# Expert loop of a mixture-of-experts block on 96 slots, with padded bias matmuls and a shorter gate

## The diff under test

The transposed tiles and all matmuls of the experts are cut from 128 to 96 columns of the stationary operand, and their outputs to 96 PSUM partitions; the transposes read 96 rows. The selector and the bias tile, until now of 64 rows, get rows 64 to 127: ones in the selector, and in the bias tile 1/64 in the columns of up and 0 elsewhere, so that the bias matmul adds one to up. The clip of up moves by one accordingly. The sigmoid reads PSUM, before the clamp; one VectorE operation then does minimum and product from PSUM; the last one caps the product at 7 x sigmoid(1.702 x 7) and multiplies by up.

```diff
-            g.memset(selbase[:], 0.0).then_inc(sem("c_sel"), 1)
+            g.memset(selbase[:], 1.0).then_inc(sem("c_sel"), 1)
             pool.wait_ge(sem("c_sel"), 1)
+            g.memset(selbase[0:2 * E, :], 0.0).then_inc(sem("c_sel"), 1)
...
+            g.memset(b_hl[2 * E:P, :].bitcast(F32), 0.0).then_inc(sem("bias_padded"), 1)
+            pool.wait_ge(sem("bias_padded"), 1)
+            g.memset(b_hl[2 * E:P, D:2 * D].bitcast(F32), 1.0 / (P - 2 * E)).then_inc(sem("bias_padded"), 1)
...
-                    last = tr(ps[:, 6 + k // 4, (k % 4) * P:(k % 4 + 1) * P], xe[:, k * P:(k + 1) * P])
+                    last = tr(ps[:, 6 + k // 4, (k % 4) * P:(k % 4) * P + SLOTS], xe[0:SLOTS, k * P:(k + 1) * P])
...
-                mm(out, lhsT=hi[:, k, :], rhs=w_hi[:, s % SPL, w], start=False, stop=False)
+                mm(out, lhsT=hi[:, k, 0:SLOTS], rhs=w_hi[:, s % SPL, w], start=False, stop=False)
...
-                    mm(ps[:, j, :], lhsT=sel_g[0:64, :], rhs=b_hl[0:64, j * 512:(j + 1) * 512],
+                    mm(ps[0:SLOTS, j, :], lhsT=sel_g[:, 0:SLOTS], rhs=b_hl[:, j * 512:(j + 1) * 512],
...
-                    mm(ps[:, 4 + j, :], lhsT=sel_d[0:64, :], rhs=b_hl[0:64, (4 + j) * 512:(5 + j) * 512],
+                    mm(ps[0:SLOTS, 4 + j, :], lhsT=sel_d[:, 0:SLOTS], rhs=b_hl[:, (4 + j) * 512:(5 + j) * 512],
...
-                A(xt_hi[:], ps[:, 6:8, :].rearrange("p a (b c) -> p (a b) c", b=4), ACT.Copy).then_inc(sem("xhi_ready"), 1)
+                A(xt_hi[:, :, 0:SLOTS], turned_slots(), ACT.Copy).then_inc(sem("xhi_ready"), 1)
...
-                act.wait_ge(sem("gate_out"), n + 1)
-                A(g_sig[:], g_act[:], ACT.Sigmoid, scale=ALPHA).then_inc(sem("gate_sigmoid"), 1)
+                act.wait_ge(sem("unit_used"), unit_end)
+                act.wait_ge(sem("gate_out"), n)
+                A(g_sig[0:SLOTS, :].rearrange("p (a c) -> p a c", a=2), ps[0:SLOTS, 0:2, :], ACT.Sigmoid,
+                  scale=ALPHA).then_inc(sem("gate_sigmoid"), 1)
...
-                TT(dst[:], ps[:, 6:8, :].rearrange("p a (b c) -> p (a b) c", b=4), src[:].bitcast(F32),
+                TT(dst[:, :, 0:SLOTS], turned_slots(), src[:, :, 0:SLOTS].bitcast(F32),
...
-                TS(two(g_act), ps[:, 0:2, :], LIMIT, None, ALU.min).then_inc(sem("gate_out"), 1)
-                TS(two(u_act), ps[:, 2:4, :], LIMIT, -LIMIT, ALU.min, ALU.max).then_inc(sem("up_out"), 1)
+                TS(halves(u_act), ps[0:SLOTS, 2:4, :], LIMIT + 1.0, 1.0 - LIMIT, ALU.min,
+                   ALU.max).then_inc(sem("up_out"), 1)
...
                 dve.wait_ge(sem("gate_sigmoid"), n + 1)
+                STT(halves(g_act), ps[0:SLOTS, 0:2, :], LIMIT, halves(g_sig), ALU.min, ALU.mult).then_inc(sem("gate_out"), 1)
                 dve.wait_ge(sem("up_out"), n + 1)
-                TT(g_act[:], g_act[:], g_sig[:], ALU.mult).then_inc(sem("gate_silu"), 1)
-                dve.wait_ge(sem("gate_silu"), n + 1)
-                STT(u_act[:], u_act[:], 1.0, g_act[:], ALU.add, ALU.mult).then_inc(sem("h_act_ready"), 1)
+                dve.wait_ge(sem("gate_out"), n + 1)
+                STT(u_act[0:SLOTS, :], g_act[0:SLOTS, :], ACT_CAP, u_act[0:SLOTS, :], ALU.min, ALU.mult).then_inc(sem("h_act_ready"), 1)
```

More of the change, by code:

```diff
@@ L11 @@
+import math
 from contextlib import ExitStack
@@ L51 @@
 ALPHA = 1.702
+ACT_CAP = LIMIT / (1.0 + math.exp(-ALPHA * LIMIT))
 G_CV, G_CG, G_Q, G_F, G_I, G_OG, G_GA, G_GB = range(8)
@@ L264, in lvl, with turned_slots @@
             return t.rearrange("p (b two m) -> p b two m", two=2, m=m)
+        def turned_slots():
+            return ps[:, 6:8, :].rearrange("p a (b c) -> p (a b) c", b=4)[:, :, 0:SLOTS]
         block = ctx.enter_context(nc.Block())
@@ L433, in _ @@
                    allow_small_or_imprecise_dtypes=True)
-            g.memset(selbase[:], 0.0).then_inc(sem("c_sel"), 1)
+            g.memset(selbase[:], 1.0).then_inc(sem("c_sel"), 1)
             pool.wait_ge(sem("c_sel"), 1)
-            g.affine_select(out=selbase[:], in_=selbase[:], compare_op=ALU.not_equal, fill=1.0, base=0,
+            g.memset(selbase[0:2 * E, :], 0.0).then_inc(sem("c_sel"), 1)
+            pool.wait_ge(sem("c_sel"), 2)
+            g.affine_select(out=selbase[0:2 * E, :], in_=selbase[0:2 * E, :], compare_op=ALU.not_equal, fill=1.0, base=0,
                             pattern=[[-1, E]], channel_multiplier=1).then_inc(sem("c_sel"), 1)
-            pool.wait_ge(sem("c_sel"), 2)
-            g.affine_select(out=selbase[:], in_=selbase[:], compare_op=ALU.not_equal, fill=1.0, base=-E,
+            pool.wait_ge(sem("c_sel"), 3)
+            g.affine_select(out=selbase[0:2 * E, :], in_=selbase[0:2 * E, :], compare_op=ALU.not_equal, fill=1.0, base=-E,
                             pattern=[[-1, E]], channel_multiplier=1).then_inc(sem("c_sel"), 1)
@@ L452, in _ @@
             pool.wait_ge(sem("xe_cleared"), 1)
+            g.memset(b_hl[2 * E:P, :].bitcast(F32), 0.0).then_inc(sem("bias_padded"), 1)
+            pool.wait_ge(sem("bias_padded"), 1)
+            g.memset(b_hl[2 * E:P, D:2 * D].bitcast(F32), 1.0 / (P - 2 * E)).then_inc(sem("bias_padded"), 1)
+            pool.wait_ge(sem("bias_padded"), 2)
             def gather(e, n):
@@ L768, in three @@
                 w = slice(c0, c0 + 512)
-                mm(out, lhsT=hi[:, k, :], rhs=w_hi[:, s % SPL, w], start=False, stop=False)
-                mm(out, lhsT=hi[:, k, :], rhs=w_lo[s % RAW][:, w], start=False, stop=False)
-                return mm(out, lhsT=lo[:, k, :], rhs=w_hi[:, s % SPL, w], start=False, stop=stop)
+                mm(out, lhsT=hi[:, k, 0:SLOTS], rhs=w_hi[:, s % SPL, w], start=False, stop=False)
+                mm(out, lhsT=hi[:, k, 0:SLOTS], rhs=w_lo[s % RAW][:, w], start=False, stop=False)
+                return mm(out, lhsT=lo[:, k, 0:SLOTS], rhs=w_hi[:, s % SPL, w], start=False, stop=stop)
             def gate_up(n, unit0, s0, hidden_before=None):
@@ L783, in gate_up @@
                     for j in range(4):
-                        last = three(ps[:, j, :], u, s0 + u, j * 512, xt_hi, xt_lo, u == GU_U - 1)
+                        last = three(ps[0:SLOTS, j, :], u, s0 + u, j * 512, xt_hi, xt_lo, u == GU_U - 1)
                     last.then_inc(sem("unit_used"), 1)
@@ L799, in down @@
                         for j in range(2):
-                            last = three(ps[:, 4 + j, :], 2 * v + k, s0 + v,
+                            last = three(ps[0:SLOTS, 4 + j, :], 2 * v + k, s0 + v,
                                          k * D + j * 512, ht_hi, ht_lo, v == DN_U - 1 and k == 1)
@@ L807, in turn_h @@
                 for k in range(KD):
-                    last = tr(ps[:, 6 + k // 4, (k % 4) * P:(k % 4 + 1) * P], u_act[:, k * P:(k + 1) * P])
+                    last = tr(ps[:, 6 + k // 4, (k % 4) * P:(k % 4) * P + SLOTS], u_act[0:SLOTS, k * P:(k + 1) * P])
                 last.then_inc(sem("h_turned"), 1)
@@ L814, in experts @@
                 table(r)
+                pe.wait_ge(sem("bias_padded"), 2)
                 pe.wait_ge(sem("table_ready"), r + 1)
@@ L1044, in xt_hi_out, with gate_sigmoid @@
                 act.wait_ge(sem("x_turned"), n + 1)
-                A(xt_hi[:], ps[:, 6:8, :].rearrange("p a (b c) -> p (a b) c", b=4), ACT.Copy).then_inc(sem("xhi_ready"), 1)
+                A(xt_hi[:, :, 0:SLOTS], turned_slots(), ACT.Copy).then_inc(sem("xhi_ready"), 1)
             def ht_hi_out(n):
                 act.wait_ge(sem("h_turned"), n + 1)
-                A(ht_hi[:], ps[:, 6:8, :].rearrange("p a (b c) -> p (a b) c", b=4), ACT.Copy).then_inc(sem("hhi_ready"), 1)
-            def gate_sigmoid(n):
-                act.wait_ge(sem("gate_out"), n + 1)
-                A(g_sig[:], g_act[:], ACT.Sigmoid, scale=ALPHA).then_inc(sem("gate_sigmoid"), 1)
+                A(ht_hi[:, :, 0:SLOTS], turned_slots(), ACT.Copy).then_inc(sem("hhi_ready"), 1)
+            def gate_sigmoid(n, unit_end):
+                act.wait_ge(sem("unit_used"), unit_end)
+                act.wait_ge(sem("gate_out"), n)
+                A(g_sig[0:SLOTS, :].rearrange("p (a c) -> p a c", a=2), ps[0:SLOTS, 0:2, :], ACT.Sigmoid,
+                  scale=ALPHA).then_inc(sem("gate_sigmoid"), 1)
             def y_out(n, unit_end):
@@ L1057, in y_out @@
                 act.wait_ge(sem("scattered"), 16 * n)
-                A(y_sb[:].rearrange("p (a c) -> p a c", a=2), ps[:, 4:6, :], ACT.Copy).then_inc(sem("y_ready"), 1)
+                A(y_sb[0:SLOTS, :].rearrange("p (a c) -> p a c", a=2), ps[0:SLOTS, 4:6, :], ACT.Copy).then_inc(sem("y_ready"), 1)
             def experts_act(r):
@@ L1072, in experts_act @@
                 xt_hi_out(base + 1)
-                gate_sigmoid(base)
+                gate_sigmoid(base, unit + GU_U)
                 peeled(GU_U + SPL - 1)
@@ L1086, in experts_act @@
                         split(u)
-                    gate_sigmoid(base + e)
+                    gate_sigmoid(base + e, first + GU_U)
                     xt_hi_out(base + e + 1)
```

(19 more changed lines are left out.)

## The computation

```python
gu = xblk @ w_gu[e] + b_gu[e]
gate, up = gu[:, :D_FF], gu[:, D_FF:]
gate = jnp.minimum(gate, SWIGLU_LIMIT)                 # 7.0
up = jnp.clip(up, -SWIGLU_LIMIT, SWIGLU_LIMIT)
hdn = (up + 1.0) * (gate * jax.nn.sigmoid(SWIGLU_ALPHA * gate))   # 1.702
return hdn @ w_dn[e] + b_dn[e]
```

## Where the time went without the edit

| | us |
|---|---|
| median of 3 runs (1970.34 to 1972.76) | 1970.41 |
| span of the profiled execution | 1967.2 |
| PE (TensorE matmul) busy in it | 1860.1 (95%) |
| PEld (TensorE weight load) busy | 1541.2 (78%) |
| DVE (VectorE) busy | 1678.1 (85%) |
| ACT (ScalarE) busy | 1142.9 (58%) |
| POOL (GpSimd) busy | 299.9 (15%) |

### One profiled run, no edit

How to read it: one execution, slowest core, us unless ns; L and a number is a source line. 1 busy time by engine, 2 the same in 40 slices (tenths; PEclk the granted TensorE clock), 3 DMA queues, 4 the chain that set the end, 5 groups by cost and what they waited for, 6 DMA issues and landing times.

```text
span 1967.2 us, 27296 instructions
## 1 busy us (share of the span) xinstructions
PE 1860.1 (95%) x9412; PEld 1541.2 (78%) x9412; DVE 1678.1 (85%) x1606; ACT 1142.9 (58%) x867; POOL 299.9 (15%) x170
## 2 busy tenths in 40 slices
PE   4999999999899949999999999999999999999993
PEld 4999998999657847888888888888888888888871
DVE  4588888988777467999999999999999999999974
ACT  4543445543344126777777776776776776776751
POOL 1000000000000010232231231232232232132110
PEclk8999999999899959999999999999999999999997
DMA  3222222222133167999999999999999999999925
GB/s 104 87 75 75 64 73 69 81 64 75 54 100 137 63 253 296 354 359 357 353 362 355 358 352 366 357 344 365 348 357 365 357 349 367 364 344 370 355 100 231
DMA packets 169024, 485.01 MB, mean 247 GB/s; under 512 B 12138, under 2 KB 94058, under 8 KB 135393
## 3 DMA queue, kind: packets, MB, share of 16 engines
q1 hardware_dynamic: 161248, 465.71, 65.2%
q0 software_dynamic: 7744, 18.89, 2.7%
HBM read 476.16 MB, written 16.78 MB: 251 GB/s over the span
## 4 chain that ended last, share of the span: by engine, by line
PE 92%; DVE 4%; DMA 2%; ACT 1%; issue 1%; SPq 0%; POOL 0%; POOLq 0%; ACTq 0%; DVEq 0%
PE ps L535 19%; PE ps L769 18%; PE ps L770 18%; PE ps L771 18%; PE ps L638 4%; PE ps L498 4%; PE ps L544 3%; PE ps L779 2%; PE ps L794 1%; DMA chosen_outputs<-y_rows 1%; PE ps L696 1%; PE ps L698 1%; PE ps L697 1%; DMA param_rows<-in_lb_logits_dram 1%; PE ps L662 0%
## 5 line engine op out<-in xcount | busy, mean ns | idle before, releaser
L1536 DVE TENSOR_TENSOR weights_lo<-raw_weights,weights_hi 128x2048 fp32r<-128x2048 f32 x384 | 868.4, 2287 | 81.5 <-ACT weights_hi L1041 76.0
L1041 ACT ACTIVATE weights_hi<-raw_weights 128x2048 fp32r<-128x2048 f32 x384 | 725.6, 1915 | 225.2 <-PE ps L771 225.2
L769 PE MATMUL ps<-weights_hi,expert_rows_t_hi 128*128 128x512 f32 x1024 | 406.5, 397 | 0.0
L771 PE MATMUL ps<-weights_hi,expert_rows_t_lo 128*128 128x512 f32 x1024 | 400.9, 391 | 0.0
L770 PE MATMUL ps<-weights_lo,expert_rows_t_hi 128*128 128x512 f32 x1024 | 400.6, 391 | 0.0
L769 PEld LDWEIGHTS ps<-weights_hi,expert_rows_t_hi 128*128 128x128 f32 x1024 | 193.2, 189 | 51.0 <-issue 12.4
L771 PEld LDWEIGHTS ps<-weights_hi,expert_rows_t_lo 128*128 128x128 f32 x1024 | 193.1, 189 | 40.8
L465 POOL COPY scatter_rows_now<-scatter_rows 96x1 int32 (+1 forms) x32 | 159.8, 4994 | 427.1 <-ACT expert_out L1058 427.1
L770 PEld LDWEIGHTS ps<-weights_lo,expert_rows_t_hi 128*128 128x128 f32 x1024 | 193.3, 189 | 38.4
L535 PE MATMUL ps<-u_hi,mixer_weights_hi 128*128 128x264 f32 (+1 forms) x768 | 209.2, 327 | 5.6 <-DVE mixer_weights_lo L1291 5.6
L535 PE MATMUL ps<-u_lo,mixer_weights_hi 128*128 128x264 f32 (+1 forms) x768 | 206.1, 323 | 0.0
(11 more groups left out here) (252 smaller groups left out, 2313.2 us busy)
## 6 DMA issues: line engine op xcount, KB each, us to landing
raw_weights<-in_w_gate_up_dram SPq DMA_DIRECT2D x256, 1024.0 KB, 7.0
raw_weights<-in_w_down_dram SPq DMA_DIRECT2D x128, 1024.0 KB, 6.9
mixer_weights<-in_w_in_dram SPq DMA_DIRECT2D x64, 512.0 KB, 4.0
mixer_weights<-in_w_rnn_out_dram SPq DMA_DIRECT2D x8, 512.0 KB, 3.5
w_o_half<-in_w_o_dram SPq DMA_DIRECT2D x2, 2048.0 KB, 8.7
mixer_weights<-in_w_conv_out_dram SPq DMA_DIRECT2D x8, 512.0 KB, 3.6
chosen_outputs<-y_rows SPq DMA_DIRECT2D x4, 1024.0 KB, 12.8
chosen_outputs<-y_rows SPq DMA_DIRECT2D x2, 2048.0 KB, 14.2
```

The costliest lines, as they stand in the source:

```text
L769: mm(out, lhsT=hi[:, k, :], rhs=w_hi[:, s % SPL, w], start=False, stop=False)
L771: return mm(out, lhsT=lo[:, k, :], rhs=w_hi[:, s % SPL, w], start=False, stop=stop)
L1041: A(w_hi[:, s % SPL, :], raw[s % RAW][:], ACT.Copy).then_inc(sem("hi_done"), 1)
L1536: TT(w_lo[s % RAW][:], raw[s % RAW][:], w_hi[:, s % SPL, :].bitcast(F32), ALU.subtract).then_inc(sem("lo_done"), 1)
```

## On the chip

New time over old: 0.9836, so faster.

The kernel after takes 1936.49 us (median of 4 runs, 1935.80 to 1942.65) against 1970.38 us before (4 runs, 1969.96 to 1972.76): 33.9 us less, a ratio of 0.9836 with a 95% interval from 0.9823 to 0.9849.

What follows compares the result with a forecast made beforehand. The prediction took the experts to be bound by TensorE's instruction stream. It summed 19.5 (gaps) + 6.7 (transposes) + 1.5 (first and last expert) - 3 (DMA), about 24 us, to 1946 us, range 1926 to 1958.

Steps and rivals of the forecast that it cites:

- The gaps: TensorE's idle "issue" between 128-row operations and 64-row bias matmuls would go: 0.61 us an expert, 19.5 us in all.
- All on the path: The 19.5 us of gaps at the bias matmuls would come off the kernel's time in full.
- was not the limit: VectorE would lose roughly 1.8 us of work an expert, giving back only 1 to 2 us at first and last expert.
- The transposes: Each expert's 16 transposes, moving 96 columns instead of 128, would save some 13 ns each, 6.7 us in all.
- No change of a 512-column matmul at 96 stationary columns: Expert matmuls would not get shorter with 96 stationary columns, as the load lies under the matmul before.
- The 3 us taken off for the DMA: Weight transfers at about 363 GB/s, share near 0.97, might turn a little gain into waits: 3 us taken off.
- First and last expert: Where engines wait for each other, less VectorE work would give back 1 to 2 us, 1.5 in the sum.
- The rival: 96 rows or columns count as another form: four changes an expert, 28 us, 1998 us; chance of slower 0.10.

## Looking back

### Why the prediction was right in direction and within its range, and which of its terms were not

The time fell by 33.9 us, from 1970.38 to 1936.49; forecast were 24 us, to 1946, with a range from 1926 to 1958; the gain was 1.4 times the forecast one. **The main cause is the padding of the bias matmuls from 64 to 128 rows.** Before, TensorE lost 0.84 us an expert where it went from 128-row operations to the 64-row bias matmuls and back. Padding alone, with one VectorE step moved so that nothing waits in its place, took 1942.8 us (27.1 us less, 0.83 us an expert); with the padding taken back from the kernel after, the time rose by 27.5 us to 1964.0 us, 22 us of it in the loop, and gaps of 0.39 us stood in the trace again.

**The gaps, forecast at 0.61 x 32 = 19.5 us: right mechanism, too small.** The 0.61 us was a remainder: the period of 36.68 us, less 150 matmuls, less 16 transposes at 1.03 us for eight. That 1.03 us is the busy time of the weight loads; what eight transposes hold up in the chain of waits is 0.87 us. The stretches at the bias themselves show 0.43 + 0.41 = 0.84 us. The forecast named idle times of 0.35 and 0.37 us wherever the rows change; ahead of the load of the down bias it is 0.17 us, so the idle times of the loads don't add up to the price either:

```profile
1229.49 0.29 PEld L794 LDWEIGHTS ps<-bias_hi_lo,select_down 64*128 64x128 f32 x2 [0.17 <-issue]
```

By the Trainium skill, TensorEngine Tiling (Array Packing), Key Properties, changing the tiling mode drains TensorE, and by its Performance Considerations a contraction of at most 64 rows is a case for row tiling: here the switch there and back cost 0.43 us at four bias matmuls and 0.41 us at two, and at 96 stationary columns or 96 rows no such gap appeared beside 128. No row of the trace names a tiling mode; that the gap is this drain is argued, and shown is only that it comes and goes with the 64 rows.

**"All on the path": true of the whole change, not of the padding.** Padding alone took only 14.8 us off. Before, the low part of the next rows ended at 1204.29 and the bias load came at 1204.57; with 0.28 us in hand, a TensorE that is 0.84 us an expert faster arrives too early, and waited 0.33 us for VectorE. With that low part put ahead of one weight unit in VectorE's order it ended 1.77 us ahead of the load, the wait was gone and the period fell from 36.23 to 35.85 us. The reordering was not run without the padding; but the gap itself is no wait for VectorE, as it was there without padding at 96 columns with the low part almost 2 us ahead. The forecast said that VectorE "was not the limit" from its busy time of 187.71 us in 200; what decides is when the one operation ends that TensorE waits for. In the full change the 96 slots shorten the two low-part operations from 1.21 to 0.95 us each and the gate loses an operation, and the low part ends 1.27 us ahead of the bias load. With the old gate put back into the kernel after, it ended 0.08 us ahead: the wait did not return and the kernel took 1937.8 us, but nothing was to spare. So the narrower tiles were enough, and the shorter gate is the reserve; no run takes the low parts' share of this by itself.

**The transposes, forecast at 6.7 us: double.** Eight went from 0.87 to 0.66 us, 26 ns each and not 13, so 0.42 us an expert, 13 us in all. The periods give a little less: 35.85 us with 128 columns, padding and transposes of 128 rows, 35.48 us with those of 96 rows, the narrower tiles around them and the shorter gate, at most 0.37 us an expert, 12 us in all.

**No change of a 512-column matmul at 96 stationary columns: wrong.** The spacing rose from 226.7 to 230.0 ns. With 128 columns put back it was 226.7 ns again in most of the period, the period fell from 35.84 to 35.48 us, and the kernel took 1929.8 us. So the narrow form took 0.36 us an expert, 11.5 us in the loop; the time of the whole kernel showed 6.7 us of it. It ate most of what the transposes gave. The forecast argued that the load lies under the matmul before, and it does lie there (its record fell from 188 to 161 ns in the loop), but that did not set the spacing. By the Trainium skill, TensorE: Matmul & The Clock Gate, LDWEIGHTS, a load takes columns divided by 1.2 in ns, whatever the rows: by it 32 columns are worth an estimated 27 ns, which the trace shows, and 64 rows with 184 ns beside 188 for 128 agree, but a load of 128 columns, an estimated 107 ns by that rule of the Trainium skill, has a record of 188 ns in the trace. By the Trainium skill, TensorE: Matmul & The Clock Gate, Weight-path perf modes, the fast weight load is on when the number of weights is 128 and the type is not FP32; no run here can show which kind of load ran. What makes up the 3.3 ns stays open, and so does whether the columns or the output partitions cause it, which changed together.

**The 3 us taken off for the DMA: nothing.** The share rose from 0.95 to 0.97 (356 to 365 GB/s) without a wait of TensorE for weights, and even 370 GB/s at 0.99, with 128 columns, made no engine wait for a transfer in the loop.

**First and last expert, forecast at 1.5 us: about 5 us.** The stretches outside the 30 periods gave 0.9 + 2.4 + 2.3 + 1.1 = 6.7 us, of which two ordinary periods explain 1.7. Part of the rest is the granted clock at the first expert. Windows of before and then of after (busy us of PE, PEld, DVE, ACT, POOL, then PEclk, DMA share, GB/s):

```profile
727.00:735.00 8.00, 5.51 (x16) 3.81 (x15) 5.11 (x3) 4.62 (x3) 1.18 (x2) 0.50 0.83 299
```

```profile
727.00:735.00 8.00, 7.68 (x27) 5.34 (x28) 4.91 (x4) 4.67 (x3) 0.54 (x1) 0.77 0.66 235
```

Behind the wait for the first gather TensorE ran at 1.2 GHz (0.50) for all of this window before, and for less of it after. The windows don't start at the same work, but the full clock came 10.5 us behind the first transposes in the kernel before and 6.9 us behind them in the kernel after. Some six fewer matmuls at 427 ns instead of 227 make 1.2 us, an estimate; the other 3.8 us are not divided up. Another 2.5 us was gained ahead of the experts, in code that the change leaves nearly as it was; in the traces of the five experiments the first transposes start at 724.4 to 726.8 us, against 726.3 before and 723.8 after, so no part of the change is named for it, and it may be chance.

The sum: 27 us in the loop, 5 us at its ends and 2.5 us ahead of it make the 34.3 us between the two profiled executions. In the loop the periods close: 36.68 to 35.85 us by the padding, to 35.48 us by the narrower transposes and what goes with them, and back to 35.84 us by the 96 columns, so 0.83 + 0.37 - 0.36 = 0.84 us. That the forecast came this near is partly luck: its gaps and transposes were too small, it took off 3 us for nothing and left out most of what lay outside the loop, and the columns, which it had at nothing, took 11.5 us back. The rival, that 96 counts as another form too and the kernel takes 1998 us, did not happen.

### What to carry to other kernels

On a TensorE-bound path, look for operations whose row count falls in another class than their neighbours': padding six bias matmuls with zero rows cost no column and gave 0.83 us of 36.68. Before you count such a gain, look in the timeline for how long before the next TensorE step its last input was ready; with 0.28 us in hand, almost half of the gain turned into a wait until one step of VectorE was moved. Relief on an engine that is not the limit can be worth no time and still give room: the shorter gate saved nothing that could be measured, but left 1.27 us in place of 0.08 us before TensorE's next step. Cutting unused stationary columns is no saving by itself: the matmul streams the same 512 columns, and here it came 3.3 ns later each time.

### What was not expected of the hardware

- 512-column fp32r matmuls follow each other at 226.7 ns with 128 stationary columns and at 230.0 ns with 96, while the weight load's record falls from 188 to 161 ns. At 128 columns too, ten spacings of 231 ns on average followed the transposes, of 96 rows or of 128, and then 226.7 ns again.
- A transpose of 96 x 128 in place of 128 x 128 takes 26 ns less in the chain (0.66 against 0.87 us for eight); in the period it was at most 23 ns.
- The profile puts a wait for VectorE down as "issue": 0.56 us at a load that began 0.06 us after the awaited operation's end.
- 367 to 371 GB/s of DMA at a share of 0.99 ran for 1 ms beside a TensorE that never paused.
